# Two heads of an mLSTM layer take their prefix tiles in pairs, seven block products in place of eight

**Trace summary.** One profiled execution on the slowest core, in us unless ns is written; L12 is line 12 of the kernel. 1 busy time (PEld: TensorE's weight loads), 2 busy tenths in 40 slices (PEclk: granted clock), 3 DMA queues, 4 the chain that ended last, 5 costly groups with the idle time before them and its releaser, 6 DMA issues.

```text
span 704.6 us, 13158 instructions; the slowest of 8 cores (700.1 to 704.6 us)
## 1 busy us (share of the span) xinstructions
PE 688.7 (98%) x4657; PEld 635.9 (90%) x4657; DVE 405.4 (58%) x715; ACT 327.0 (46%) x628; POOL 158.6 (23%) x94
## 2 busy tenths in 40 slices
PE   8999999999999999999999999999999998999994
PEld 7999999999988888898888889888888898988994
DVE  4895736677865443637544273764554458665453
ACT  4745614666444334335423433544334157386451
POOL 3242321100313221124231111722221021114320
PEclk9999999999999999999999999999999999999898
DMA  8333404266514223173422216713221243564651
GB/s 235 143 124 132 150 32 148 90 195 185 171 60 150 61 91 97 34 205 137 148 62 88 83 35 204 241 63 120 90 90 38 91 144 110 155 185 120 183 171 61
DMA packets 26624, 86.77 MB, mean 123 GB/s; under 512 B 3388, under 2 KB 5184, under 8 KB 26432
## 3 DMA queue, kind: packets, MB, share of 16 engines
q1 hardware_dynamic: 26112, 85.89, 38.6%
q10 hardware_dynamic: 448, 0.04, 0.0%
HBM read 81.67 MB, written 4.26 MB: 122 GB/s over the span
## 4 chain that ended last, share of the span: by engine, by line
PE 92%; DVE 2%; issue 2%; DMA 2%; ACT 1%; SPq 0%; DVEq 0%; ACTq 0%
PE bank L624 30%; PE bank L626 29%; PE bank L625 29%; DMA raw_late<-w_all 2%; PE bank L837 0%; DVE rs L1635 0%; SPq L483 0%; PE bank L654 0%; PE bank L842 0%; PE bank L894 0%; PE bank L870 0%; DVE Wt L1513 0%; PE bank L620 0%; PE bank L878 0%; DVE Cf L1570 0%
## 5 line engine op out<-in xcount | busy, mean ns | idle before, releaser
L624 PE MATMUL bank<-kvh,xth 128*128 128x512 f32 (+2 forms) x560 | 196.1, 350 | 1.1 <-DVE kvl L1237 1.1
L626 PE MATMUL bank<-kvh,xtl 128*128 128x512 f32 (+2 forms) x560 | 194.7, 348 | 0.0
L625 PE MATMUL bank<-kvl,xth 128*128 128x512 f32 (+2 forms) x560 | 193.9, 346 | 0.0
L567 POOL TENSOR_TENSOR xraw<-xraw,cols 128x1024 f32<-128x1024 f32 x54 | 112.4, 2084 | 275.7 <-DMA xraw<-x_pre 214.9
L626 PEld LDWEIGHTS bank<-kvh,xtl 128*128 128x128 f32 x560 | 105.3, 188 | 13.8
L624 PEld LDWEIGHTS bank<-kvh,xth 128*128 128x128 f32 x560 | 105.3, 188 | 13.6 <-issue 1.5
L625 PEld LDWEIGHTS bank<-kvl,xth 128*128 128x128 f32 x560 | 105.5, 188 | 12.1
L624 PE MATMUL bank<-xnh,sth 128*128 128x264 f32 (+1 forms) x384 | 110.9, 289 | 0.3 <-DVEq L1572 0.3
L626 PE MATMUL bank<-xnh,stl 128*128 128x264 f32 (+1 forms) x384 | 109.5, 285 | 0.0
L625 PE MATMUL bank<-xnl,sth 128*128 128x264 f32 (+1 forms) x384 | 109.3, 285 | 0.0
L1230 DVE TENSOR_TENSOR stl<-raw,sth 128x1024 fp32r<-128x1024 f32 x62 | 79.1, 1277 | 38.0 <-ACT sth L951 35.9
(11 more groups left out here) (380 smaller groups left out, 1252.7 us busy)
## 6 DMA issues: line engine op xcount, KB each, us to landing
raw<-w_all SPq DMA_DIRECT2D x87, 512.0 KB, 4.9
xraw<-x_pre SPq DMA_DIRECT2D x56, 512.0 KB, 4.6
xo<-x_own SPq DMA_DIRECT2D x2, 532.0 KB, 9.6
xres<-x_own SPq DMA_DIRECT2D x1, 1056.0 KB, 8.6
c<-C_start SPq DMA_DIRECT2D x4, 258.0 KB, 5.6
C_own_out<-Cf SPq DMA_DIRECT2D x4, 258.0 KB, 3.1
C_smp_out<-c SPq DMA_DIRECT2D x4, 258.0 KB, 3.9
memT<-mem_T SPq DMA_DIRECT2D x1, 1024.0 KB, 5.9
```

The costliest lines, as they stand in the source:

```text
L567: pool.tensor_tensor(r, r, gmain.unsqueeze(2).broadcast_to([P, KD, P]), ALU.mult).then_inc(S["x_scaled"], 1)
L624: pe.matmul(out, lhs[0], rhs[0], start=first, stop=False, skip_group_check=True)
L625: pe.matmul(out, lhs[0], rhs[1], start=False, stop=False, skip_group_check=True)
L626: return pe.matmul(out, lhs[1], rhs[0], start=False, stop=last, skip_group_check=True)
```

**Starting point.**

| what | value |
|---|---|
| time, median of 3 (lowest to highest) | 703.99 us (703.3 to 706.44) |
| span of the profiled execution, slowest core | 704.6 us (cores 700.1 to 704.6) |
| TensorE matmul busy (PE) | 688.7 us, 98% |
| TensorE weight load busy (PEld), beside the matmuls | 635.9 us, 90% |
| VectorE (DVE) busy | 405.4 us, 58% |
| ScalarE (ACT) busy | 327.0 us, 46% |
| GpSimd (POOL) busy | 158.6 us, 23% |
| moved by DMA | 86.77 MB, mean 123 GB/s |

**Reference program.**

```python
proj = rms_norm(x, g_norm) @ w_in          # x: 2048 x 1024, w_in: 1024 x 8200
q, k, v, o_pre, z_ml, i_pre, f_pre, ... = split(proj)   # q, k, v: 4 heads x 256
# per head, over all tokens s that precede a core's own:
C_new = w_C * C + sum_s w_s * outer(k_s, v_s)           # 256 x 256 (and n_new for the keys alone)
h = (w_inter * (q @ C) + (q k^T * decays) @ v) / max(|den|, exp(-m))
y = concat(rms_norm(sigmoid(o_pre) * h) * silu(z_ml), conv branch, memory attention)
out = rms_norm(x + y @ w_out)
```

**Patch.** Heads 0 and 1 keep their prefix as it was, head by head. Heads 2 and 3 are taken together, two tiles (2q, 2q+1) at a time. The tokens of the pair form a 2 x 2 block matrix A (tile x half of the 1024 features) and the weights a 2 x 2 block matrix B (half of the features x head, 512 columns of k and v each); A B is made of seven block products of 128 tokens x 512 features x 512 columns, of 12 matmuls each. GpSimd makes the four sums S1 to S4 of x for each pair; ScalarE and VectorE split all seven left operands. VectorE makes T1 to T4 of the weights once, during the prefix of head 1, in two pieces each; all seven right operands are split and stay resident, in place of the three-buffer stream. The seven results are combined by five additions on VectorE and one copy on ScalarE, and the states of heads 2 and 3 are summed in two pairs of banks. Own tokens of heads 1, 2 and 3 follow after the pairs, in a row of `ft` jobs, and load and split their weights of k and v again through the stream. In the first part, the 14 state updates of head 0 go two to an `ft` job where they went one to a job. The low parts of weights are no longer made on GpSimd ahead of head 3's own tokens. Many semaphores are merged into two counters.

The diff, cut to its core:

```diff
+XQ = 4
+XQ_PLACE = (0, 2, 1, 3)
+PAIRS = PT // 2
...
+X_OF = ("A11", "S2", "A12", "S1", "S3", "A22", "S4")
+W_OF = ("B11", "T2", "B21", "T1", "T3", "T4", "B22")
+NJ = len(X_OF)
+P1, P6, P2, P5, P7, P4, P3 = range(NJ)
+S_PLACE = {"S1": 0, "S2": 1, "S3": 2, "S4": 3}
+PAIRED = 2
+MADE = ((2, 0, P2), (3, 1, P7), (2, 1, P4), (3, 0, P3))
+W_STEPS = (("load", "B11", 0, "R0"), ("load", "B12", 0, "R1"), ("load", "B22", 0, "R2"), ("load", "B21", 0, "R3"),
+           ("sum", "T1", 0, "Y0", "R1", "R0"), ("split", "B11", 0, "R0"), ("load", "B11", 1, "R0"), ("sum", "T2", 0, "Y1", "R2", "Y0"),
+           ("late",),
+           ("sum", "T3", 0, "Q0", "R2", "R1"), ("load", "B12", 1, "R1"), ("load", "B22", 1, "R2"),
+           ("split", "T2", 0, "Y1"), ("split", "T1", 0, "Y0"), ("split", "B21", 0, "R3"), ("sum", "T4", 0, "Y0", "Y1", "R3"), ("load", "B21", 1, "R3"),
+           ("sum", "T1", 1, "Y1", "R1", "R0"), ("split", "B11", 1, "R0"), ("sum", "T2", 1, "R0", "R2", "Y1"), ("sum", "T3", 1, "Q1", "R2", "R1"),
+           ("split", "T1", 1, "Y1"), ("sum", "T4", 1, "Y1", "R0", "R3"), ("split", "T2", 1, "R0"), ("split", "B21", 1, "R3"),
+           ("split", "T3", 0, "Q0"), ("split", "T3", 1, "Q1"),
+           ("last",), ("split", "T4", 0, "Y0"), ("split", "T4", 1, "Y1"), ("load", "B22", 0, "L0"), ("load", "B22", 1, "L1"),
+           ("split", "B22", 0, "L0"), ("split", "B22", 1, "L1"))
...
+    for i in range(PT):
+        jobs.append(("pre", 1, i))
+        jobs += [(step, 0) for step in steps.get(i, ())]
+        if i < 6:
+            jobs += early[len(early) * i // 6:len(early) * (i + 1) // 6]
+        else:
+            jobs += middle[len(middle) * (i - 6) // 7:len(middle) * (i - 5) // 7] if i < 13 else []
+        if i == PT - 2:
+            jobs.append(("pair_x", 0))
+        if i == PT - 1:
+            jobs += [("x", t) for t in range(3)]
+    for q in range(PAIRS):
+        for j in range(NJ):
+            jobs.append(("prod", q, j))
+            u = 2 * PT + 4 * q
+            if q == 0 and j == P1:
+                jobs += [("upd", 2 * PT - 1)] + end + [("keep", 1)]
+            if j == P1 and q + 1 < PAIRS:
+                jobs.append(("pair_x", q + 1))
+            jobs += {P1: [("upd", u - 2)], P6: [("upd", u - 1)]}.get(j, []) if q else []
+            jobs += {P7: [("upd", u)], P3: [("upd", u + 1)]}.get(j, [])
+    u = 2 * PT + 4 * PAIRS
+    jobs += [ft("k", 1, 0), ("upd", u - 2), ft("k", 1, 1), ("upd", u - 1), ft("v", 1, 0), ("state", 1), ft("v", 1, 1), ft("q", 1, 0), ("turn", 1),
+             ft("q", 1, 1), ft("o", 1, 0), ("scores", 1), ft("o", 1, 1), ft("z", 1, 0), ("inter", 1), ft("z", 1, 1), ("intra", 1), ft("zx", 0), ("den", 1),
...
-        lead = LEAD + 4 if name[0] == "z" and name[1] in (1, 2) else LEAD
-        at = max(stream[s - 2][0], j - lead) if s >= STREAM else jobs.index(("pre", 0, 9 + s))
+        if s < STREAM:
+            at = jobs.index(("pre", 0, 9 + s))
+        elif s in refill:
+            at = refill[s]
+        else:
+            at = max(stream[s - STREAM + 1][0], j - LEAD)
         prep[at].append(("w", name, s))
...
-            if i == 0:
-                wait(pe, S["C_taken"], 4 * h)
+            first, last = i == 0, i == PT - 1
+            if p == PT:
+                pe.wait_ge(S["C_taken"], 4)
+            if h >= PAIRED:
+                q, made = divmod(p - PAIRED * PT, 4)
+                h = MADE[made][0]
+                first, last = q == 0 and made < 2, q == PAIRS - 1 and made >= 2
+                if p == PAIRED * PT:
+                    pe.wait_ge(S["kept"], 2)
             for d in range(2):
                 c = slice(P * d, P * (d + 1))
-                m = split_product(bank[2 + d][:, 0:HE], (kh[:, p % 2, c], kl[:, p % 2, c]), (vh[:, p % 2, :], vl[:, p % 2, :]), i == 0, i == PT - 1)
+                m = split_product(states_of(h)[d][:, 0:HE], (kh[:, p % 2, c], kl[:, p % 2, c]), (vh[:, p % 2, :], vl[:, p % 2, :]), first, last)
...
+        def pair_product(q, j):
+            n = product(q, j)
+            even, odd, third = pair_banks(q)
+            out = {P1: even, P2: even, P4: even, P6: odd, P7: odd, P5: third, P3: third}[j]
+            pe.wait_ge(S["xq_low"], n + 1)
+            if q == 0:
+                pe.wait_ge(S["wt_low"], wt_split(W_OF[j], 1))
+            if j in (P1, P6, P5) and q == 0:
+                at = {P1: 0, P6: 1, P5: 2}[j]
+                wait_freed(max(g for g in range(group_of("ft", "k", 1, 0)) if g % RING == at))
+            if j == P1 and q:
+                pe.wait_ge(S["u3_made"], q)
+            elif j == P6 and q:
+                pe.wait_ge(S["k2_made"], q)
+            elif j == P2:
+                pe.wait_ge(S["p1_kept"], q + 1)
+            elif j == P5 and q:
+                pe.wait_ge(S["v1_made"], q)
+            elif j == P7:
+                pe.wait_ge(S["u2_made"], q + 1)
+            elif j == P4:
+                pe.wait_ge(S["kv_low"], key_steps(PAIRED * PT + 4 * q + 1))
+            elif j == P3:
+                pe.wait_ge(S["v2_made"], q + 1)
+            w = W[W_OF[j]]
+            for k in range(4):
+                m = split_product(out[:, :], (xq[:, XQ_PLACE[n % XQ], 0, k], xq[:, XQ_PLACE[n % XQ], 1, k]), (w[:, :, 0, k:8:4, :], w[:, :, 1, k:8:4, :]),
+                                  k == 0 and j in (P1, P6, P5, P4), k == 3 and j not in (P1, P6, P5))
+            m.then_inc(S["products"], 1)
...
+        def sum_quarters(q):
+            p = 2 * PT + 2 * q
+            first, second = xraw[:, p % XRAW], xraw[:, (p + 1) % XRAW]
+            a11, a12, a21, a22 = first[:, 0:4], first[:, 4:8], second[:, 0:4], second[:, 4:8]
+            s1, s2, s3, s4 = (sst[:, n] for n in range(4))
+            if q == 0:
+                pool.wait_ge(S["wt_low"], wt_split("T3", 1))
+            pool.wait_ge(S["x_scaled"], steady(p + 1))
+            for name, out, a, b, op in (("S1", s1, a21, a22, ALU.add), ("S2", s2, s1, a11, ALU.subtract), ("S3", s3, a11, a21, ALU.subtract),
+                                        ("S4", s4, a12, s2, ALU.subtract)):
+                if q:
+                    pool.wait_ge(S["xq_low"], product(q - 1, X_OF.index(name)) + 1)
+                if name in ("S2", "S4"):
+                    pool.wait_ge(S["s_made"], 4 * q + (1 if name == "S2" else 2))
+                pool.tensor_tensor(out, a, b, op).then_inc(S["s_made"], 1)
...
+        def split_quarter(n):
+            q, j = divmod(n, NJ)
+            p, name = 2 * PT + 2 * q, X_OF[j]
+            if name[0] == "S":
+                act.wait_ge(S["s_made"], 4 * q + S_PLACE[name] + 1)
+                of = sst[:, S_PLACE[name]]
+            else:
+                tile, half = p + (name[1] == "2"), 4 * (name[2] == "2")
+                act.wait_ge(S["x_scaled"], steady(tile))
+                of = xraw[:, tile % XRAW, half:half + 4]
+            if n >= XQ:
+                act.wait_ge(S["products"], n - XQ + 1)
+            else:
+                act.wait_ge(S["kv_projected"], 2 * PT - (n < 2))
+            act.activation(xq[:, XQ_PLACE[n % XQ], 0], of, ACT.Copy).then_inc(S["xq_high"], 1)
...
+        def keep_product(q, j):
+            if j == P1:
+                act.wait_ge(S["products"], product(q, j) + 1)
+                wait(act, S["u3_made"], q)
+                act.activation(p1s[:, :], pair_banks(q)[0][:, :], ACT.Copy).then_inc(S["p1_kept"], 1)
+            elif j == P2:
+                act.wait_ge(S["products"], product(q, j) + 1)
+                scale_keys(PAIRED * PT + 4 * q, pair_banks(q)[0])
+            elif j == P7:
+                act.wait_ge(S["v2_made"], q + 1)
+                scale_keys(PAIRED * PT + 4 * q + 1, v2s)
+            elif j == P4:
+                act.wait_ge(S["k2_made"], q + 1)
+                scale_keys(PAIRED * PT + 4 * q + 2, u3s)
+            elif j == P3:
+                act.wait_ge(S["v1_made"], q + 1)
+                scale_keys(PAIRED * PT + 4 * q + 3, u2s)
...
+        def split_wt(name, piece, of):
+            if name[0] == "B":
+                if of[0] == "L":
+                    act.wait_ge(S["wt_loaded" + of[1]], 48)
+                else:
+                    act.wait_ge(*wt_loaded(name, piece))
+            else:
+                act.wait_ge(*wt_summed(name, piece))
+            if name in ("T2", "B21", "T1"):
+                act.wait_ge(*stepped("rows", 0))
+                act.wait_ge(S["C_updated"], 4)
+                act.wait_ge(S["C_stored"], 16)
+                act.wait_ge(S["c0_stored"], 16)
+            elif name == "T3":
+                act.wait_ge(S["wt_low"], wt_split("B21", 1))
+                act.wait_ge(*wt_summed("T4", 1))
+            elif name in ("T4", "B22"):
+                act.wait_ge(S["kv_projected"], 2 * PT)
+            act.activation(W[name][:, piece, 0], wt_place(of), ACT.Copy).then_inc(S["wt_high"], 1)
...
+            dve.wait_ge(S["xq_high"], n + 1)
```

(100 more changed lines are left out.)

387 lines of the change are left out of this document (266 added, 121 removed).

**Effect.** Change in run time: +8.4%.

The kernel takes 764.13 us (median of 4 runs, 762.85 to 765.97) where the kernel before took 704.23 us on the same chips: a ratio of 1.0844, 95% interval 1.082 to 1.0868. It is 60 us slower.

A forecast was written before the change was run, and what follows sets the result against it. The prediction took TensorE to bound the kernel where the change acts: 704 us, less 19 us for matmuls removed, plus 5 us of new waits, gave 690 us, with 685 to 700 us in 8 of 10 cases.

The forecast's parts named there:

- The saving: Heads 2 and 3: 588 matmuls of 512 columns in place of 672, 84 fewer at 0.227 us each, 19.0 us less.
- The paired part keeps TensorE busy: Pairs of heads 2 and 3: 22 us of TensorE per pair against some 11.5 us of VectorE, waits looking back 2.7 us.
- Weights formed beside head 1's prefix: Head 1's prefix: VectorE gets 8 sums and some 10 splits of weights, 23 us where 37 us were free.
- New waits of 5 us in all: Head 0's paired updates, start of the pairs, return to the stream, steps of heads 1 and 2: 5 us of waits together.
- The strongest way to the other side: Own-token row: three weight buffers fall behind, some 36 jobs lose 0.7 us each (25 us), ending at 710 us; slower overall 0.09.

**Why the prediction was wrong.**

The prediction was 690 us (685 to 700) and the kernel took 764.13 us, ratio 1.0844 to the kernel before. The main cause is that the new order of the work makes TensorE wait. Its idle time grew from 15.9 to 73.5 us, and its granted clock fell from 0.991 to 0.966, since it resumed at half clock after most of its longer waits. By the distances between matmul starts, a rough measure, 59 us more waits and 16 us more of slowed matmuls, less 18 us saved, make up the 58 us between the two profiled spans. The matmuls of the seven products ran at the forecast pace of 0.227 us.

- **The saving (right).** The step was: 84 matmuls of 512 columns fewer, at 0.227 us, are 19.0 us. By the distances between matmul starts, TensorE's work at full pace fell by 17.8 us (664.6 to 646.8 us).
- **The paired part keeps TensorE busy (right, but for its start).** From the first product to the last it was busy 156.57 of 159.90 us. An addition of 512 columns took 0.68 us against an estimate of 0.6. Half-tile splits took 0.71 us from the sums and 1.11 us from the x tiles, against 0.65: the seven x-tile splits during which GpSimd stood still took 0.68 us, the others up to 1.82 us. At the start there were two waits. The first, 3.0 us, stood behind the key and value split of the last tile of head 1; the second, 3.3 us, was for an addition behind the late splits of the weight block B22, which took 2.31 us each beside GpSimd's sums and not 1.22.
- **Weights formed beside head 1's prefix (wrong).** The step was: VectorE gets 23 us of sums and splits where it had 37 us free, so TensorE waits for nothing. This compares busy times and says nothing of order. VectorE was no busier there than before (39.99 against 42.56 us between 190 and 270 us), yet TensorE waited 22.0 us for split x tiles. SyncE, which issues the loads, has one list, and in it the x loads stood behind weight loads that waited for VectorE (one of these waits lasted 23.1 us); VectorE came to the awaited step only after the next x tile was split. With the x loads issued two tiles earlier, and nothing else changed, those waits were 5.1 us and the kernel took 751.3 us: 13 of the 60 us.
- **New waits of 5 us in all (wrong: some 59 us, and the clock on top).** This was the mis-sized term of the sum. In the 277 us of own tokens and memory attention TensorE waited 33 us, where the kernel before waited 7.6 us in its whole span. The prediction compared that row with the tail of before, busy 48.84 of 50 us, but that tail had memory-query projections laid between the steps of the last head and of the softmax, and the steps of heads 1 and 2 had prefix tiles of 6.2 us between them. With the tail's jobs back in the order of before, beside the moved x loads, the kernel took 740.0 us, against 751.3 us without: 11 us from order alone. Leaving out the stores of two states and the reload of the sample state gave 7 us (757.4 us). The longest single wait of the row, 3.56 us, followed a low part that took VectorE 4.14 us and not 1.23, beside one multiplication of 3.60 us on GpSimd; no run moved that multiplication.
- **The price of a wait (left out).** The sum had none for the clock. Behind one wait of 2.72 us the granted clock was 0.51 for 3.4 us, in which 14 matmuls were done in place of 30. Idle matmuls in eleven waits, 23.5 us of added work, made the kernel 8 us faster: 743.4 us, against 751.3 us with the moved x loads and no idle matmuls.
- **The strongest way to the other side (the right place, a part of the mechanism).** It had the three weight buffers of the own-token row falling behind, ending at 710 us. With the twelve own units of k and v not loaded and not split, TensorE's idle time in that row fell from 37.8 to 31.2 us, but its clock there fell from 0.96 to 0.93, and the kernel took 761.2 us, 3 to 5 us less. With every second low part on GpSimd it took 771.1 us, 7 us more. So the pace of the stream is a small part of the 60 us; order and the steps that the splits stand behind gave more (11 and 7 us).

What stays open: the two order edits together, x loads and tail, leave 740.0 us, 54 us above what the work alone would give (704 less 18). The traces place the rest in the steps of heads 1 and 2, the start of the pairs and the clock behind each wait, but no run took these apart, and the effects don't simply add: moved x loads, the stores and the reload left out, and every second low part on GpSimd together took 744.8 us, where their single effects sum to 751 us.

**What to carry to other kernels.**

Free busy time of an engine doesn't say that new work fits. Follow each in-order list, the DMA-issuing one too: a load that waits for a compute step holds back every load behind it, and if that step stands behind one of those loads, the two form a loop whose turn sets the pace. When large jobs are taken out of a list, ask which chains of small steps they covered. Where TensorE was full before, a new wait can cost more than its length: 3.4 us at half clock behind it are 1.7 us more. The length of the wait did not settle it here (1.00 behind 2.52 us, 0.55 behind 1.57 us), so look at the clock behind each one. And when a step is several times its usual length, look at what the other engines did beside it.

**What the runs showed of the hardware.**

Filling a wait with useless matmuls can pay: 193 of them, 23.5 us, took 8 us off the kernel, with the mean clock up from 0.969 to 0.985 and more. The same subtraction of 1024 columns took 1.26 us on average on VectorE and 2.46 us on GpSimd.

VectorE's two-input steps on SBUF tiles took longer while GpSimd worked: the subtraction of 1024 columns 4.14 us beside a GpSimd multiplication of 3.60 us, 1.23 us with GpSimd idle; that of 512 columns 0.68 us with GpSimd idle and up to 1.82 us beside its work in the paired part. The additions of the products, which read one input from a PSUM bank, kept their 0.68 us beside it.
